# The second prompt tile's memory attention moved behind the first expert routing, which is done one head at a time

## The chip, the cores and the metric

One core of a Trainium2 chip. The core has a matmul engine (TensorE, PE), a vector engine (VectorE, DVE), an activation engine (ScalarE, ACT), a general one (GpSimd, POOL) and a sync engine (SyncE, SP) whose queue issues most plain transfers. Sixteen DMA engines move the data. The metric is the device time of one execution in microseconds (us); lower is better.

## The reference

One decoder layer, all in float32, for a prompt of 256 tokens (two tiles of 128) and a sample group of 32 tokens. After the mixer (HGRN2 and NSA heads, `w_out`, LayerNorm 1) come the two parts that the change touches:

```
# memory attention, 4 heads of 256, 256 memory tokens
q = (x @ w_q).reshape(B, T, MEM_HEADS, MEM_HD)
s = einsum('bthd,bmhd->bhtm', q, mem_k) * MEM_HD ** -0.5
p = softmax(s);  o = einsum('bhtm,bmhd->bthd', p, mem_v) @ w_o
x = layer_norm(DN_ALPHA * x + o)                       # LayerNorm 2

# PEER: 8 heads, each with two sets of 128 sub-keys, 128*128 experts
qh = (x @ w_q).reshape(n, PEER_HEADS, 2, PEER_KEY_DIM)
s = einsum('nhcd,hckd->nhck', qh, sub_keys)
s1, i1 = top_k(s[:, :, 0], 16);  s2, i2 = top_k(s[:, :, 1], 16)
top_s, j = top_k(all 256 sums s1 + s2, 16)             # 16 experts a head
h = gelu(einsum('nd,nhkd->nhk', x, u_tab[e]))
y = einsum('nhk,nhkd->nd', softmax(top_s) * h, v_tab[e])
```

## The kernel before

**The front.** The prompt's mixer, memory attention and first query group run in one written order on each engine; a planner gives every result a bank of PSUM in the order of the list of `prompt_jobs` (bank n % 8 for job n), and `copy_out` lets ACT copy the odd jobs and DVE the even ones. A job waits until its bank's previous job was copied out. The names: `x1T` is the turned input of memory attention, `mq` its queries (two halves c of 512 columns), `mqT` those turned, `mk`/`mv` memory keys and values, `ms` scores, `mpT` turned weights, `mo` outputs, `mw` the product with `w_mem_o`, `x2T` the turned input of PEER, `skeyT` the turned sub-keys, `pq`/`pqT`/`ps` PEER's queries, their turned form and scores ("a quad" of tile t and head pair q). Weights come in groups of 512 columns (2 MB) through three buffers `wbuf`, in the order of `W_GROUPS`; SP issues one when the last reader of the buffer has filled its bank.

**The peer loop.** There are 9 groups g of 32 steps (`PICK`), one group for two heads of a tile (8 for the prompt) and the last for the sample, so 288 steps n. At a step POOL gathers the 128 rows of `peer_u` that the tile's 128 tokens chose (512 KB, six slots u), DVE multiplies them with the tile's x (one custom instruction, L1289) and frees the slot. POOL gathers the rows of `peer_v` of step m into ten slots v, and PE multiplies four of them at a time (L1786), about 37 steps behind. In group 0, the first ten v gathers are issued at steps `V_EARLY` to `V_EARLY` + 9, one behind each u gather; from step 42 on each step has one u and one v gather, in this order on POOL's queue. A u gather waits until DVE is through with the step six before.

`experts(g)` on DVE is the routing of group g: 43 pieces (top 16 of the four score rows, sums, top 16 of them, index arithmetic) that end in the indices `Ei` (the gathers wait for them) and `E4` (PE turns them for the v gathers). Group 0 is routed in one go before the loop; group g+1 is routed in pieces of three between the steps k = 4 to 20 of group g, the sample's (g + 1 = 8) in pieces of four from k = 12.

**The order.** `Stream.upto` and `pace` weave the loop's steps between the rest: `SIDE` lists each later job (the other quads, the sample's whole layer) with the step by which every engine has gone through that much of the loop. Every gather of the loop waits for the first routing, and the first v gather also for `mw` of tile 1.

Of the kernel before, what the change touches and what calls it, by code (L numbers as in the profile page):

```python
# [13 lines left out]
P = 128  # L14
# [28 lines left out]
V_EARLY = 12  # L43
# [73 lines left out]
def prompt_jobs():  # L117
# [41 lines left out]
HID_STEPS = 4  # L159

# [20 lines left out]
def score_jobs(u):  # L181
# [9 lines left out]
    (quad_jobs(1, 0), 9, 10), (quad_jobs(1, 1), 13, 14), (quad_jobs(1, 2), 18, 19),  # L191
    (quad_jobs(0, 3), 23, 24), (quad_jobs(1, 3), 28, 29),
    *cmp_jobs(34),
    ([("att", 2), ("kE", 2)], 82, 83),
    ([("oin", 2), ("ost", 2)], 85, 86),
    ([("US", b) for b in range(N_SAMPLE)], 87, 91),
    ([("gs", 0), ("gs", 1), ("sc4", 0)], 92, 92),
    (key_jobs(0, 0), 93, 94), (key_jobs(0, 1), 95, 96), ([("oT", 2), ("spcT", 0)], 97, 97),
    (key_jobs(0, 2), 98, 99), ([("imp", 0), ("skT", 0, 0, 2), ("skT", 0, 1, 2)], 100, 101),
    (key_jobs(0, 3), 102, 103), ([("impj", 0)], 104, 104), ([("skT", 0, 2, 2), ("skT", 0, 3, 2)], 105, 106),  # L200
    (score_jobs(0), 107, 108), ([("sc4", 1)], 110, 110),
    ([("spT", 0, k) for k in range(4)], 114, 116), ([("spv", 0)], 120, 120),
    (key_jobs(1, 0), 120, 121), ([("spcT", 1), ("spvT", 0)], 122, 124),
    (key_jobs(1, 1), 124, 125), ([("imp", 1), ("skT", 1, 0, 2), ("skT", 1, 1, 2)], 126, 127),
    (key_jobs(1, 2), 128, 129), (key_jobs(1, 3), 130, 131), ([("impj", 1)], 131, 131),
    ([("skT", 1, 2, 2), ("skT", 1, 3, 2)], 132, 133),
    (score_jobs(1), 134, 135),
    ([("spT", 1, k) for k in range(4)], 141, 143), ([("spv", 1)], 146, 146), ([("spvT", 1)], 149, 149),
    ([("wop", c) for c in range(2)], 152, 152), ([("wo", 2, c) for c in range(2)], 153, 153),
    ([("x1T", 2, c) for c in range(2)], 158, 158),  # L210
    ([("mqp", c) for c in range(2)], 160, 160), ([("mqs", c) for c in range(2)], 161, 161), ([("mqT",)], 162, 162),
    ([("smkT", b, q) for b in range(4) for q in range(4)], 164, 175), ([("sms", 0)], 178, 178),
    ([("smpT", 0)], 182, 182), ([("smo", 0, k) for k in range(2)], 184, 185),
    ([("smkT", 4, q) for q in range(4)], 187, 189), ([("smoT", 0, k) for k in range(2)], 190, 190),
    ([("smkT", b, q) for b in range(5, 8) for q in range(4)], 191, 199), ([("sms", 1)], 202, 202),
    ([("smpT", 1)], 206, 206), ([("smo", 1, k) for k in range(2)], 208, 209), ([("smoT", 1, k) for k in range(2)], 211, 211),
    ([("mwp", c) for c in range(2)], 215, 215), ([("mw", 2, c) for c in range(2)], 216, 216),
    ([("x2T", 2, c) for c in range(2)], 221, 221),
    ([("skeyTs", q) for q in range(4)], 222, 223),
    ([("pqp", c) for c in range(2)], 223, 223), ([("pqs", c) for c in range(2)], 224, 224),  # L220
    ([("pqp", c) for c in range(2, 4)], 226, 226), ([("pqs", c) for c in range(2, 4)], 227, 227), ([("pqTs",), ("pss",)], 229, 230),
# [13 lines left out]
W_GROUPS = [("w_in", HF, ("zf", 3)), ("w_in", 2560, ("zp", 2)), ("w_in", HQ, ("zf", 7)), ("w_in", NQ, ("zq", 3)),  # L235
            ("w_in", 1024, ("zp", 0)), ("w_in", 3072, ("zp", 3)), ("w_in", 1536, ("zp", 1)),
            ("w_mem_k", 0, ("mk", 0, 1)), ("w_out", 0, ("wo", 1, 0)), ("w_out", GW, ("wo", 1, 1)), ("w_mem_k", GW, ("mk", 1, 1)),
            ("w_mem_q", 0, ("mq", 1, 0)), ("w_mem_q", GW, ("mq", 1, 1)), ("w_mem_v", 0, ("mv", 0, 1)), ("w_mem_v", GW, ("mv", 1, 1)),
            ("w_mem_o", 0, ("mw", 1, 0)), ("w_mem_o", GW, ("mw", 1, 1))] + [("peer_w_q", GW * c, ("pq", 1, c)) for c in range(4)]
WG = {(name, o // GW): n for n, (name, o, _) in enumerate(W_GROUPS)}  # L240
W_DMAS = [3 if name == "w_out" else 8 if (name, o) == ("w_in", NQ) else 1 for name, o, _ in W_GROUPS]
# [5 lines left out]
def w_value(n):  # L247

    return 16 * sum(W_DMAS[i] for i in range(n % 3, n + 1, 3))

# [45 lines left out]
def layer_kernel(nc, A, O):  # L296
# [12 lines left out]
    s_w = [sem(f"s_w{i}") for i in range(3)]  # L309
# [24 lines left out]
    u_free, v_done, e_ready, w_ready, eti_ready = (sem(n) for n in "u_free v_done e_ready w_ready eti_ready".split())  # L334
# [30 lines left out]
    wbuf = [at(f"wbuf{i}", 16 * i, [P, KC, GW]) for i in range(3)]  # L365
# [3 lines left out]
    qn, kn = at("qn", 76.5, [P, 4, T_PROMPT]), at("kn", 80.5, [P, 2, T_PROMPT])  # L369
# [2152 lines left out]
```

## Time and profile before

| | |
|---|---|
| median of 3 runs | 1339.97 us (1337.71 to 1343.52) |
| the profiled execution | 1344.55 us, of which 1342.7 us are the profile's span |
| PE busy | 851.3 us (63%) |
| DVE busy | 718.2 us (53%) |
| POOL busy | 656.4 us (49%) |
| ACT busy | 224.1 us (17%) |
| gather queue | 318.82 MB, 61.1% of the 16 engines' span |
| SP's queue | 110.46 MB, 23.8% |
| moved in all | 430.10 MB, mean 320 GB/s |
| the longest wait of POOL | 220.1 us, until 364.03 us, for the first routing |

An engine's share is an average over stages with different limits. PE leads in the front, and the gathers start only at 364 us; from there on it is another engine's turn, so each stretch has to be read by itself. Busy time of POOL is the issue of gathers, not their transfer.

### The profile page before, as it was taken

To read this page: it belongs to the slowest core of one execution; us is meant where nothing else is said; L and a number is where in the kernel's file an instruction comes from. 1 tells how busy PE (TensorE), PEld (TensorE's weight loads), DVE (VectorE), ACT (ScalarE), POOL (GpSimd) and SP (SyncE) were. 2 spreads that over 40 slices of the span, in tenths; PEclk is the share of its full clock that TensorE was granted. 3 is DMA by queue.
4 is the path that set the end of the run, shared out by engine and by line. 5 is a ranking of instruction groups with operands and counts; after the bars stand their busy time and mean duration, and the time that the engine had idled before them with its cause. 6 is when DMAs were issued, how large, how long until landed. Compare 5 with 4: busy or idle time off the path is not lost.

```text
span 1342.7 us, 12875 instructions
## 1 busy us (share of the span) xinstructions
PE 851.3 (63%) x4531; PEld 436.9 (33%) x4531; DVE 718.2 (53%) x1806; ACT 224.1 (17%) x430; POOL 656.4 (49%) x631
## 2 busy tenths in 40 slices
PE   7999899998878686758535453554553335323343
PEld 5666554455434453536213120121221111000010
DVE  1233673122686773687585783495564534944432
ACT  2211441122122332201111100120120111000000
POOL 3000100000176677766777674476573454777772
PEclk9999899999999898978657766666776776656578
DMA  6774233532399999999999999999999999999995
GB/s 222 204 224 131 59 126 113 196 130 94 120 346 410 382 392 396 394 399 366 411 406 409 407 407 331 411 411 413 413 410 398 409 395 370 400 355 377 391 386 199
DMA packets 146271, 430.10 MB, mean 320 GB/s; under 512 B 26048, under 2 KB 33664, under 8 KB 143008
## 3 DMA queue, kind: packets, MB, share of 16 engines
q0 software_dynamic: 87168, 318.82, 61.1%
q1 hardware_dynamic: 59040, 110.46, 23.8%
q8 instruction: 37, 0.61, 0.2%
q14 instruction: 26, 0.21, 0.0%
HBM read 422.31 MB, written 6.52 MB: 319 GB/s over the span
## 4 chain that ended last, share of the span: by engine, by line
PE 34%; POOL 24%; DMA 24%; issue 9%; DVE 6%; ACT 2%; SPq 0%; POOLq 0%; DVEq 0%; ACTq 0%
PE banks L1846 18%; DMA u<-in_peer_u,Ei 13%; POOL v L821 12%; POOL u L821 11%; DMA v<-in_peer_v,ETi 6%; PE banks L1786 3%; PE banks L1853 2%; DMA wbuf<-in_w_in 2%; DMA ws<-in_peer_w_q 2%; DVE u L1289 2%; PE banks L2202 1%; PE banks L2163 1%; PE banks L2010 1%; PE banks L2190 1%; DMA wbuf<-in_peer_w_q 1%
## 5 line engine op out<-in xcount | busy, mean ns | idle before, releaser
L1289 DVE CUSTOM_DVE_ANT_0 u<-u,xt 128x1024 f32<-128x1024 f32 x288 | 351.7, 1224 | 323.9 <-DMA u<-in_peer_u,Ei 319.5
L821 POOL DMA_INDIRECT u<-in_peer_u,Ei x288 | 296.2, 1029 | 428.3 <-DVE E L1268 220.1
L1786 PE MATMUL banks<-v,wz 128*32 128x512 f32 x1104 | 218.0, 913 | 315.2 <-DMA v<-in_peer_v,ETi 287.4
L821 POOL DMA_INDIRECT v<-in_peer_v,ETi x276 | 303.9, 1101 | 88.6 <-issue 81.0
L1786 PEld LDWEIGHTS banks<-v,wz 128*32 128x32 f32 x1104 | 43.1, 143 | 427.3 <-issue 407.7
L836 POOL TENSOR_TENSOR z<-z,par 128x512 f32<-128x512 f32 x2 | 2.5, 1269 | 125.7 <-ACT zs L971 125.7
L1846 PE MATMUL banks<-wbuf,x2T 128*128 128x512 f32 x128 | 58.1, 608 | 5.8 <-issue 2.7
L2202 PE MATMUL banks<-subT,w1s 128*128 128x252 f32 x256 | 58.1, 385 | 3.0 <-issue 3.0
L1846 PE MATMUL banks<-wbuf,memT 128*128 128x512 f32 x128 | 55.9, 593 | 0.0
L2202 PEld LDWEIGHTS banks<-subT,w1s 128*128 128x128 f32 x256 | 48.9, 194 | 18.3 <-issue 10.9
L1846 PE MATMUL banks<-wbuf,xT 128*128 128x512 f32 (+1 forms) x128 | 49.7, 546 | 2.0 <-DMA wbuf<-in_w_in 2.0
L1846 PEld LDWEIGHTS banks<-wbuf,x2T 128*128 128x128 f32 x128 | 24.3, 195 | 34.9 <-issue 34.9
L1846 PEld LDWEIGHTS banks<-wbuf,memT 128*128 128x128 f32 x128 | 24.1, 190 | 28.9 <-issue 28.7
L1846 PEld LDWEIGHTS banks<-wbuf,xT 128*128 128x128 f32 x128 | 24.1, 190 | 26.4 <-issue 22.4
L1853 PE MATMUL banks<-xT,wbuf 128*128 128x288 f32 x128 | 31.6, 408 | 0.0
L1846 PE MATMUL banks<-wbuf,mixT 128*128 128x512 f32 x64 | 27.9, 594 | 1.6 <-issue 1.6
L1846 PE MATMUL banks<-wbuf,mixTm 128*128 128x512 f32 x64 | 27.9, 594 | 1.4 <-issue 1.4
L1846 PE MATMUL banks<-wbuf,x1T 128*128 128x512 f32 x64 | 27.9, 593 | 1.0 <-ACT mqT L498 1.0
L917 ACT ACTIVATE gcur<-hcur 128x32 f32<-128x32 f32 x9 | 2.1, 230 | 151.0 <-DVE hcur L1289 130.4
L1853 PEld LDWEIGHTS banks<-xT,wbuf 128*128 128x128 f32 x128 | 24.2, 190 | 8.2 <-issue 1.7
L2410 PE MATMUL banks<-cst,mck 128*128 128x128 f32 x128 | 21.6, 333 | 7.4 <-DMA mck<-in_cache_mem_k 6.2
L498 ACT ACTIVATE KTm<-banks 128x512 f32<-128x512 f32 x32 | 17.5, 599 | 51.4 <-PE banks L2410 51.3
(441 smaller groups left out, 1248.1 us busy)
## 6 DMA issues: line engine op xcount, KB each, us to landing
wbuf<-in_w_in SPq DMA_DIRECT2D x4, 2048.0 KB, 16.2
wbuf<-in_peer_w_q SPq DMA_DIRECT2D x4, 2048.0 KB, 10.0
mck<-in_cache_mem_k SPq DMA_DIRECT2D x8, 1024.0 KB, 15.4
mcv<-in_cache_mem_v SPq DMA_DIRECT2D x8, 1024.0 KB, 13.0
ws<-in_peer_w_q SPq DMA_DIRECT2D x4, 2048.0 KB, 19.0
u<-in_peer_u,Ei POOLq DMA_INDIRECT x288
v<-in_peer_v,ETi POOLq DMA_INDIRECT x276, 10.6
wbuf<-in_w_mem_k SPq DMA_DIRECT2D x2, 2048.0 KB, 9.1
```

What stands on the lines that cost most here:

```text
L498: ins = nc.scalar.activation(dst, src, ACT.Copy, scale=1.0 if scale is None else scale)
L821: return nc.gpsimd.indirect_dma_start(out=dst, out_offset=None, in_=table, in_offset=bass.IndirectOffsetOnAxis(ap=index, axis=0)).then_inc ...
L836: nc.gpsimd.tensor_tensor(gate, gate, bc(hng[0:n], 1, H), ALU.mult).then_inc(s_gz, 1)
L1289: v.tensor_tensor_reduce(out=uslot[n % USLOTS][:, :], in0=uslot[n % USLOTS][:, :], in1=xt[:, g // 4, :], scale=1.0, scalar=0.0, op0=ALU.mu ...
L1786: ins = mm(psum[32 * j:32 * j + 32, c, :], wz[:, o % 2, i, j, :], vbuf(m + j)[:, GW * c:GW * c + GW], start=first, stop=last)
L1846: ins = mm(o[0:n, 0:w], xs[:, k, t0:t0 + n], wt[:, k, 0:w], start=(k == 0), stop=(k == KC - 1))
L1853: ins = mm(o[:, 0:n], wt[:, k, cols:cols + P], xs[:, k, 0:n], start=(k == 0), stop=(k == KC - 1))
L2010: ins = mm(o[:, K * i:K * i + K], qn[r, h % 4, t0:t0 + P], kn[r, br, 0:K], start=True, stop=True)
L2163: ins = mm(o[:, P * m:P * m + P], pqT[n % 2][:, m, :], skT[:, 4 * q + m, :], start=True, stop=True)
L2190: ins = tr(o[:, P * m:P * m + P], rows[:, P * n:P * n + P], ident)
L2202: ins = mm(split(o[:, 0:4 * NCB], NCB), w1s[:, n, :], part, start=(n == 0), stop=(n == 15))
L2410: ins = tr(o[:, P * m:P * m + P], mck[s % 2][:, i, P * c:P * c + P], ident)
```

## The change

1. Memory attention of tile 1 leaves the front but for the first half of its queries, `mq` (1, 0), which now stands between `skeyT` and `x2T` of tile 0. The other half, `mqT`, `ms`, `mpT`, `mo` of tile 1 are jobs of `SIDE` at steps 0 and 2, and `mw` of tile 1 at step `MW1` = 15.
2. The first quad is done as two single heads (`pqa`, `pqTa`, `psa`), and `experts(0)` as `experts(0, 0, 1)` and `experts(0, 1, 1)`. The gathers of steps 0 to 15 wait for the first head's indices and for `mq` (1, 1), whose weights lie where the u slots are.
3. `V_EARLY` goes from 12 to 18. The weights get five buffers, and several tiles move. The first group of `w_mem_o` now lies where v slots are, so those wait for `mw` (1, 1).
4. Everything of the sample stands 8 steps later. Its routing runs from step 241 to 248 in pieces of six (before: 236 to 244 in pieces of four).

```diff
-V_EARLY = 12
+V_EARLY = 18
 (prompt_jobs)
-    jobs += [("mqT", 0, k) for k in range(2)] + [("mq", 1, c) for c in range(2)]
-    jobs += [("ms", 0, k) for k in range(2)] + [("mqT", 1, k) for k in range(2)] + [("mv", 0, 0)]
-    jobs += [("ms", 1, k) for k in range(2)] + [("mv", 0, 1)] + [("mv", 1, t) for t in range(2)]
+    jobs += [("mqT", 0, k) for k in range(2)] + [("mv", 0, 0)]
+    jobs += [("ms", 0, k) for k in range(2)] + [("mv", 0, 1)] + [("mv", 1, t) for t in range(2)]
...
-    jobs += [("mpT", 1, k) for k in range(2)] + [("skeyT", q) for q in range(4)] + [("mo", 1, 0)]
+    jobs += [("skeyT", q) for q in range(4)] + [("mq", 1, 0)]
     jobs += [("x2T", 0, c) for c in range(2)]
-    return jobs + quad_jobs(0, 0) + [("mo", 1, 1)]
+    return jobs + [(name, r) for r in range(2) for name in ("pqa", "pqTa", "psa")]
 (SIDE)
-    ([("mw", 1, c) for c in range(2)], 0, 0),
-    (quad_jobs(0, 1), 1, 1), (quad_jobs(0, 2), 4, 5),
-    ([("x2T", 1, c) for c in range(2)], 7, 7),
+    ([("mq", 1, 1), ("mqT", 1, 0), ("mqT", 1, 1), ("ms", 1, 0), ("ms", 1, 1)], 0, 0),
+    (quad_jobs(0, 1), 1, 1),
+    ([("mpT", 1, k) for k in range(2)] + [("mo", 1, k) for k in range(2)], 2, 2),
+    ([("mw", 1, c) for c in range(2)], MW1, MW1),
+    (quad_jobs(0, 2), MW1 + 1, MW1 + 1), ([("x2T", 1, c) for c in range(2)], MW1 + 4, MW1 + 4),
...
-    *cmp_jobs(34),
+    *cmp_jobs(42),
...
-    ([("pqp", c) for c in range(2, 4)], 226, 226), ([("pqs", c) for c in range(2, 4)], 227, 227), ([("pqTs",), ("pss",)], 229, 230),
+    ([("pqp", c) for c in range(2, 4)], 234, 234), ([("pqs", c) for c in range(2, 4)], 235, 235), ([("pqTs",), ("pss",)], 237, 238),
 (POOL)
-                if k == 0:
+                if n == 0:
+                    pool.wait_ge(e_half, 1)
+                    filled(pool, ("mw", 0, 1))
+                    filled(pool, ("mq", 1, 1))
+                elif k == 0 or n == PICK // 2:
                     pool.wait_ge(e_ready, 2 * g + 2)
-                if n == 0:
-                    filled(pool, ("skeyT", 3))
...
 (DVE, experts(g, first, count): every tile cut to the heads asked for)
-            v.tensor_copy(Ei[:, g % 2, :], Ef[:, :]).then_inc(e_ready, 1)
-            v.tensor_copy(E4[:, :, :], bc(Ef[:, :], 1, 4)).then_inc(e_ready, 1)
+            v.tensor_copy(Ei[:, g % 2, kk], Ef[:, kk]).then_inc(e_ready if first + count == 2 else e_half, 1)
+            if first + count == 2:
+                v.tensor_copy(E4[:, :, :], bc(Ef[:, :], 1, 4)).then_inc(e_ready, 1)
 (DVE, the loop)
+                    start, last, each = (17, 24, 6) if g == NGRP - 2 else (4, 20, 3)
...
+                    if n == 6:
+                        gates(0)
 (DVE, the front)
-        copy_quad(dve, 0, 0, 0)
-        filled(dve, ("mpT", 1, 1))
-        for _ in experts(0):
-            pass
-        gates(0)
+        for r in range(2):
+            copy_first(dve, r)
+            for _ in experts(0, r, 1):
+                pass
+        mem_max(1)
...
+        stream.upto(2)
+        mem_weighted(1)
         residual("mw", 1)
         norm(1, small[:, 170:190], s_lnv, s_lnr, 4, None, None, s_ln)
-        stream.upto(36)
+        stream.upto(42)
 (PE, behind x2T of tile 0)
+        for r in range(2):
+            o = begin(("pqa", r))
+            for k in range(KC):
+                ins = mm(o[:, 0:256], x2T[0][:, k, :], wt[:, k, 256 * r:256 * r + 256], ...)
+            done(ins, ("pqa", r))
...
+            evacuated(pe, ("pqa", r))
...
+        mem_queries(1, [1])
+        turn_queries(1)
+        mem_scores(1)
+        quad(0, 1, 1)
+        pace(pe, ("mpT", 1, 0))
+        turn_mem(1)
+        mem_values(1)
         pace(pe, ("mw", 1, 0))
         all_evacuated([("mo", 1, k) for k in range(2)])
         by_tile("mw", "w_mem_o", 1)
-        quad(0, 1, 1)
         quad(0, 2, 2)
```

`copy_first(eng, r)` copies `pqa`, `pqTa` and `psa` of head r, each by the engine of its job number. The jobs from `pqa` of head 0 on are numbers 137 to 142, so ACT copies `pqa` 0, `psa` 0 and `pqTa` 1, and DVE `pqTa` 0, `pqa` 1 and `psa` 1. Of the four groups of `peer_w_q`, the second is now loaded as soon as `mq` (1, 0) is filled (before: `mw` (1, 0)); the third still follows `mw` (1, 1) and the fourth `pq` (1, 0).

## Rows read from the trace of the kernel before

**Rows 1.** The page's slices of 33.6 us: DMA share in tenths, rate
```profile
DMA  6774233532399999999999999999999999999995
GB/s 222 204 224 131 59 126 113 196 130 94 120 346 410 382 392 396 394 399 366 411 406 409 407 407 331 411 411 413 413 410 398 409 395 370 400 355 377 391 386 199
```

**Rows 2.** Windows: busy of PE, PEld, DVE, ACT, POOL; clock; DMA share; GB/s
```profile
320.00:340.00 20.00, 16.06 (x70) 10.68 (x69) 8.93 (x16) 3.87 (x9) 0.00 (x0) 0.91 0.00 0
...
400.00:420.00 20.00, 16.89 (x55) 8.18 (x55) 13.19 (x32) 3.58 (x6) 13.82 (x13) 1.00 1.03 402
...
1160.00:1180.00 20.00, 6.95 (x32) 1.28 (x32) 16.01 (x37) 1.51 (x2) 16.04 (x14) 0.59 0.98 370
1180.00:1200.00 20.00, 7.28 (x32) 1.35 (x32) 8.78 (x16) 0.23 (x1) 15.74 (x15) 0.59 0.97 352
```

**Rows 3.** Chain that ended last, 224 to 366 us: start, us, what
```profile
254.86 13.97 PE banks L1846 x32
268.83 3.45 PE banks L2095 x16
272.28 0.87 PE banks L2085 x8
...
305.84 3.81 PE banks L2132 x32
...
310.37 13.98 PE banks L1846 x32
```

**Rows 4.** Timeline of PE, front and first group: start, us, line
```profile
279.86 3.62 PE L2095 MATMUL banks<-KTp,mqT 128*128 128x256 f32 x16
...
325.05 1.91 PE L2145 MATMUL banks<-cst,skey 128*128 128x128 f32 x16
...
331.81 1.85 PE L1839 MATMUL banks<-cst,xt 128*128 128x128 f32 x8
335.48 7.11 PE L1846 MATMUL banks<-wbuf,x2T 128*128 128x512 f32 x16 [1.82 <-DVE x2T L517]
...
388.12 8.77 PE L1846 MATMUL banks<-wbuf,x2T 128*128 128x512 f32 x16 [2.66 <-issue]
```

**Rows 5.** Timeline of DVE: first routing, steps 5 and 15, the sample's routing
```profile
346.80 0.88 DVE L1228 MAX8 tv<-sc 128x8 f32<-128x128 f32 x4 [2.01 <-ACT sc L498]
...
362.85 0.18 DVE L1267 CAST Ei<-Ef 128x32 int32<-128x32 f32 x1
...
379.67 1.21 DVE L1289 CUSTOM_DVE_ANT_0 u<-u,xt 128x1024 f32<-128x1024 f32 x1
...
401.38 1.22 DVE L1289 CUSTOM_DVE_ANT_0 u<-u,xt 128x1024 f32<-128x1024 f32 x1
...
1141.85 0.87 DVE L1228 MAX8 tv<-scs 128x8 f32<-128x128 f32 x4
```

**Rows 6.** Timeline of POOL: first u gather, first and third v gather
```profile
364.03 1.06 POOL L821 DMA_INDIRECT u<-in_peer_u,Ei  x1 [220.11 <-DVE E L1268]
...
384.39 1.36 POOL L821 DMA_INDIRECT v<-in_peer_v,ETi  x1 [0.30 <-issue]
...
391.83 1.94 POOL L821 DMA_INDIRECT v<-in_peer_v,ETi  x1 [0.30 <-issue]
```

**Rows 7.** Windows of 5 us around the first gathers
```profile
355.00:360.00 5.00, 5.00 (x13) 2.28 (x12) 4.72 (x17) 1.72 (x3) 0.00 (x0) 1.00 0.66 193
...
385.00:390.00 5.00, 2.34 (x8) 1.10 (x7) 4.93 (x18) 3.02 (x9) 4.08 (x4) 0.81 0.85 267
...
395.00:400.00 5.00, 3.44 (x17) 1.94 (x16) 4.90 (x15) 1.19 (x2) 3.77 (x5) 1.00 0.87 284
```

**Rows 8.** Timeline of PE: the sample's last weights and scores
```profile
1109.74 3.64 PE L1821 MATMUL banks<-ws,x2Ts 128*32 128x512 f32 x16 [9.92 <-DMA ws<-in_peer_w_q]
1119.41 3.64 PE L1821 MATMUL banks<-ws,x2Ts 128*32 128x512 f32 x16 [6.03 <-DMA ws<-in_peer_w_q]
...
1129.84 1.06 PE L2482 MATMUL banks<-skTs,pqTs 128*32 128x128 f32 x32
```

More of the change, by code:

```diff
@@ L211 @@
[L211 to L216, printed above, removed]
@@ new lines @@
+    ([("smkT", b, q) for b in range(5, 8) for q in range(4)], 199, 207), ([("sms", 1)], 210, 210),
+    ([("smpT", 1)], 214, 214), ([("smo", 1, k) for k in range(2)], 216, 217), ([("smoT", 1, k) for k in range(2)], 219, 219),
+    ([("mwp", c) for c in range(2)], 223, 223), ([("mw", 2, c) for c in range(2)], 224, 224),
+    ([("x2T", 2, c) for c in range(2)], 229, 229),
+    ([("skeyTs", q) for q in range(4)], 230, 231),
+    ([("pqp", c) for c in range(2)], 231, 231), ([("pqs", c) for c in range(2)], 232, 232),
@@ L247, in w_value @@
 def w_value(n):
-    return 16 * sum(W_DMAS[i] for i in range(n % 3, n + 1, 3))
+    return 16 * sum(W_DMAS[i] for i in range(n + 1) if W_BUF[i] == W_BUF[n])
 def s_value(n):
@@ L615, in copy_quad, with copy_first @@
         copy_out(eng, ("ps", t, q), sc[:, t, 4 * q:4 * q + 4, :], split(bank(("ps", t, q)), P))
+    def copy_first(eng, r):
+        two = slice(2 * r, 2 * r + 2)
+        for name, dst in (("pqa", pqst[:, two, :]), ("pqTa", pqT[0][:, two, :]), ("psa", sc[:, 0, two, :])):
+            copy_out(eng, (name, r), dst, split(bank((name, r))[:, 0:256], P))
     @block.sync
@@ L635, in weights @@
             w = ZC - 3 * GW if (name, o) == ("w_in", 3072) else w
-            dst, src, done = wbuf[n % 3], A[name][0], s_w[n % 3]
-            if n >= 3:
-                filled(sp, W_GROUPS[n - 3][2])
+            b = W_BUF[n]
+            dst, src, done = wbuf[b], A[name][0], s_w[b]
+            held = [i for i in range(n) if W_BUF[i] == b]
+            if held:
+                filled(sp, W_GROUPS[held[-1]][2])
             if name == "w_out":
@@ L717, in _ @@
         weights(11)
+        filled(sp, ("pv", 1))
+        sp.wait_ge(s_kvout, 192)
         weights(12)
+        weights(14)
         weights(13)
+        weights(15)
         for c in range(2):
@@ L733, in _ @@
                 evacuated(sp, ("mv", c, t))
-        sp.dma_start(O[10][0, 0].rearrange("(t p) h d -> p t (h d)", p=P), mvt[:, :, :]).then_inc(s_mkout, 16)
+        for t in range(2):
+            sp.dma_start(O[10][0, 0, P * t:P * t + P].rearrange("p h d -> p (h d)"), mvt[t][:, :]).then_inc(s_mkout, 16)
         weights(18)
@@ L1246, in experts @@
                 yield
-            yield from best16([(cv[:, r], cj[:, r], cand[:, r]) for r in range(2)])
-            V(v.tensor_tensor(texp[:, :, :], cv[:, :, :], cv[:, :, 0:1].to_broadcast([P, 2, 16]), ALU.subtract), s_tmx)
+            yield from best16([(cv[:, r], cj[:, r], cand[:, r]) for r in heads])
+            V(v.tensor_tensor(texp[:, hh, :], cv[:, hh, :], cv[:, hh, 0:1].to_broadcast([P, count, 16]), ALU.subtract),
+              s_tmx if first + count == 2 else None)
             yield
-            flat = cj[:, :, :].rearrange("p h k -> p (h k)")
@@ L2164, in quad @@
             done(ins, ("ps", t, q))
-        all_evacuated([("skeyT", q) for q in range(4)])
-        quad(0, 0, 0)
-        mem_values(1, [1])
+        all_evacuated([("skeyT", q) for q in range(4)] + [("x2T", 0, c) for c in range(2)])
+        wt = landed(WG["peer_w_q", 0])
+        for r in range(2):
+            o = begin(("pqa", r))
+            for k in range(KC):
+                ins = mm(o[:, 0:256], x2T[0][:, k, :], wt[:, k, 256 * r:256 * r + 256], start=(k == 0), stop=(k == KC - 1))
+            done(ins, ("pqa", r))
+            o = begin(("pqTa", r))
+            evacuated(pe, ("pqa", r))
+            for m in range(2):
+                ins = tr(o[:, P * m:P * m + P], pqst[:, 2 * r + m, :], ident)
+            done(ins, ("pqTa", r))
+            o = begin(("psa", r))
+            evacuated(pe, ("pqTa", r))
+            for m in range(2):
+                ins = mm(o[:, P * m:P * m + P], pqT[0][:, 2 * r + m, :], skT[:, 2 * r + m, :], start=True, stop=True)
+            done(ins, ("psa", r))
+        mem_queries(1, [1])
[5 more added lines that the diff above has]
+        mem_values(1)
         pace(pe, ("mw", 1, 0))
```

218 lines of the change are left out of this document (107 added, 111 removed).

## The prediction

> **What bounds the kernel now.** I read the page's slices first: from 201 to 369 us the DMA engines are busy to half or less, and from 369 us to the end they are full [rows 1]. The windows of 20 us sharpen it. Between 320 and 340 us nothing is moved at all, while PE is 16 of 20 us busy; from 400 us on the engines are full at 402 GB/s; and behind the sample's last transfer, at 1160 to 1200 us, POOL is busy 15.7 to 16 of 20 us with 14 or 15 gathers and the rate is only 352 to 370 [rows 2]. So there are two kernels: a front in which PE's chain decides, and a loop in which bytes (or, late, POOL's issue) decide. The chain of waits says the same: in the front one PE block follows the other [rows 3]. A microsecond cut from the front is therefore worth a microsecond only if the DMA engines have gathers to do in it. I keep two books: when the first gather goes out, and how long the engines then stand without work.
>
> One gather is 128 rows of 4096 bytes, 524,288 bytes; at the full rate near 0.41 MB/us (the better slices of rows 1) that is 1.28 us. A weight group of 2 MB is 5.1 us.
>
> **Step 1, the front gets shorter.** From the chain ahead of `x2T` of tile 0 go `mq` of tile 1 (13.97 us, and about 1 us of waiting ahead of it), `mqT` (0.87) and `ms` (3.45) [rows 3]: 19.3 us. `mw` of tile 0 started at 310.37 and ran 13.98, so it ends at 305.1 instead of 324.35. The norm behind it hid `skeyT`, `mpT` and half of `mo`; now `skeyT` (1.9, rows 4) and `mq` (1, 0) (half of 13.97) take 8.8 us, which is more than the 7.5 us from 324.35 to the old `x2T` at 331.81. `x2T` starts at 313.9, and `pqa` 0 at 317.6 (old: 335.48) [rows 4]. The weights for this order are in time: no group is wanted less than 14 us after its buffer is free, and 2 MB are 5.1 us of DMA.
>
> **Step 2, the first head.** `pqa` 0 is 8 products of 256 columns, as `ms` at 279.86 was: 3.6 us for 7.11 [rows 4]. From the end of the old quad's queries (342.6) to DVE's first operation (346.80) were 4.2 us of copies, transposes and scores; for half the columns I take 2.9. DVE starts at 324.1. The old routing took from 346.80 to 363.03, 16.2 us [rows 5]. About 1.4 of it are small instructions whose length does not halve; the rest halves, and each dependent pair now has less to hide its gap: 9.4 us (bounds 8.1, a plain half, and 11). The first indices stand at 333.5.
>
> **Step 3, what the first gather really waits for.** It also needs `mq` (1, 1). On PE that stands behind `psa` of head 1, and `pqa` of head 1 is copied out by DVE, on whose queue that copy stands behind the whole routing of head 0. So PE waits from about 327 to 334, and `psa` 1 is done 2.3 us after the indices, at 335.8. Then come the 7 us of `mq` (1, 1). PE has idled by then; the block at 388.12, behind such a pause, took 8.77 us instead of 7.11 [rows 4], in a window whose granted clock was 0.81, so partly at 1.2 GHz instead of 2.4 [rows 7]; I take 8.8. That gives 344.6, and with 0.9 of waking POOL the first gather goes out at 345.5, against 364.03 [rows 6]: 18.5 us earlier. Without this wait it would be 29 us.
>
> **Step 4, the slots stand still.** Six gathers are 7.7 us of DMA. DVE is in the second head's routing until 345.9, then waits for `ms` of tile 1, which needs the copies of `mq` (1, 1), its transposes (0.87) and 3.6 us of products: 350.8. Two row maxima, the loop's steps 0 and 1, and the weighting of tile 1's softmax take it to 355.8, steps 2 to 4 to 359.6. There it waits for PE, which turns `E4` for the v gathers and makes the quad (0, 1), the input of the second routing, behind `ms`: 350.8 + 7.1 + 4.2 = 362. From step 5 on DVE interleaves the second routing; the ten steps from 379.67 to 401.38 took 21.7 us before [rows 5] and take the same, so step 12 ends at 381.4 and step 15 comes at 386.7. On PE behind the quad: `mpT` 0.9, copies 0.8, `mo` 3.8, copies 0.7, `mw` 14.0 (rows 3), from 362 to 382.4. POOL's first v gather needs both (step 18 of u, six behind step 12, and `mw` (1, 1)), which are ready together: 382.6. Until then only 18 u gathers, 23 us of DMA, are on offer in the 36 us from 346.4. The engines stand still for 13.5 us (bounds 8 and 20). In the kernel before, `mw` of tile 1 lay under DVE's routing and cost nothing; the cover is gone, and the LayerNorm behind it, which ran while the first gather was on its way, now falls into the loop. Its few microseconds on DVE are covered, because the third `peer_w_q` group and the first v gathers are queued just then.
>
> **Step 5, the ledger.** I compare when both kernels have moved the same: 28 u gathers, 10 v gathers and the last three `peer_w_q` groups. That is 48.6 + 15.3 us of DMA. Before, it began at 355.7 with the second group; it lost 2.4 us until the first gathers flowed (share 0.66 in the first window) and 4.8 us between 385 and 400, where the rate was 267 to 288 GB/s for 410 [rows 7]: 426.8. After, the second group is loaded in the idle front; 346.4 + 13.5 + 48.6 + 10.2 (the third group, and the fourth which is still owed) + 2.4 for the dip = 421.1. The lead is 5.7 us. The dip is a choice between 0 and 4.8. In the old one DVE was 4.9 of 5 us busy [rows 7] and an issue on POOL took 1.36 to 1.94 us instead of 1.06 [rows 6]; the new v gathers meet the end of the same routing, with a 2 MB transfer from SP's queue to fill it, so I take half.
>
> The Trainium skill's page SBUF — State Buffer, section "SBUF: two separate sides", says that a GpSimd-issued DMA starves when a two-port VectorE instruction locks it out of the ports through which it writes descriptors. The rows of that stretch agree in kind, 1.9 us for an issue beside a busy DVE. By that rule the new kernel, which issues its first six gathers beside the second head's routing and all v gathers beside the second group's, would pay the whole dip, and the lead would be 3.3 us.
>
> **Step 6, the rest of the loop.** 318 MB of gathers remain bound by bytes or issue, and the lead is handed on. The sample's work comes 8 steps later, so 16 gathers go from the stretch with gathers alone (352 to 370 GB/s, rows 2) to a full one: 16 times 0.1 us, 1.7 us gained. Against it, the sample's routing gets 7 steps instead of 9: DVE needs 16.2 us and 7 times 1.25, 25.0 us, for 7 steps, which take 18.7 at the pace of 15 gathers in 20 us [rows 2]; it falls 6.3 us behind where over 9 steps it fell 3.5. Six slots hide much of that; I charge 1.5. The other moves (buffers, five semaphores, the sample's indices) add no instruction, and the two waits on old output transfers (`s_stout`, `s_mkout`) are for things landed long before. Together 0.
>
> **Sum.** 5.7 and 0.2, so 6 us less: 1344.55 would become 1338.5 in a profiled execution. That execution lay 4.6 us above the median of the runs, and the difference carries over: 1340.0 - 6.0 = 1334.0. About 0.5% (6.7 us) is what a measurement of this kernel can tell from no change.
>
> **The rivals.**
> *The whole front is gained.* If the stand-still of step 4 is mostly filled, because DVE frees slots sooner or `mw` comes early, the 18.5 us of step 3 come through: 1321.5. For it speaks that DMA is free in the front; against it that only six slots exist and none is freed before `ms` of tile 1. Chance 0.2.
> *The change moves the stand-still only.* The engines lose 13.5 us in a hole instead of waiting in the front; with its upper bound of 20 the lead is gone: 1340. Chance 0.17.
> *The sample's routing comes too late (slower).* Its scores are ready at step 238 and DVE wants them at 241. Before, PE made them at 1129.84, behind waits of 9.92 and 6.03 us for weights [rows 8], and DVE began six steps on, at 1141.85 [rows 5]: 11 us of margin. Three steps leave half of that, 5 us. If PE's weights come later against the gathers than that, DVE stops, no u slot is freed, and POOL's one queue stops with it; a repeat of the 16 us wait costs 16 - 6: 1350. It decides from 5 us of lateness on. Against it: DVE and PE are held by the same full DMA. Chance 0.13.
> *My forecast*, a lead of 2 to 11 us (1329 to 1338), has the other 0.5.
>
> The range takes in the first rival's end and most of the last one's: 1321 to 1346. Faster by over 0.5% are the first rival and over half of my case: 0.49. Within 0.5% are the rest of mine and the second: 0.34. Slower: 0.17.
>
> **What the profile after would show.** Right: the first u gather near 345, right behind the end of `mq` (1, 1) and some 10 us behind the first half `Ei`; a hole in the DMA share between 352 and 382; the first v gather near 383 with `mw` (1, 1); DMA full from there. Wrong: a first gather near 335 (step 3), a share near 1 from 350 on (step 4), or, at step 241, DVE idle ahead of the sample's first maximum. The prediction fails if the lead at the tenth v gather is not handed on to the end.

## The result: 1.2% slower

| | before | after |
|---|---|---|
| median | 1339.55 us (4 runs, 1337.71 to 1343.52) | 1357.94 us (4 runs, 1351.63 to 1365.66) |
| the profiled execution | 1344.55 us, span 1342.7 | 1355.74 us, span 1353.9 |
| first u gather | 364.03 us | 344.17 us |
| DVE at step 32 of the loop | 442.6 us | 426.0 us |
| DVE at step 36 | 451.1 us | 456.4 us |
| DVE at the last step (287) | 1281.3 us | 1292.8 us |

The ratio is 1.012 with a 95% interval of 1.008 to 1.0159. The prediction was 1334.0, faster, in 1321 to 1346: wrong in sign and outside its range.

The table already says where to look. The lead of 20 us at the first gather was real, 16.6 us of it were still there at step 32, and four steps later it had turned into a loss of 5. Here is what answers to the rows of before. First the page's slices of 33.8 us (DMA share in tenths, rate):

```profile
DMA  6774234541699499999999999999999999999995
GB/s 228 192 219 133 61 125 170 204 154 62 222 342 373 157 408 411 395 384 409 347 374 406 408 407 405 345 411 411 415 411 412 397 409 395 384 348 396 391 375 210
```

Beside [rows 1] one digit stands out: a 4, with 157 GB/s, in the fourteenth slice (440 to 474 us), behind slices that are full. The front's hole at 320 us was there before. The new one is a hole in the loop. The windows (columns as in [rows 2]) show it:

```profile
380.00:400.00 20.00, 5.13 (x7) 2.19 (x7) 18.94 (x46) 0.20 (x1) 12.18 (x13) 0.58 0.96 362
400.00:420.00 20.00, 14.95 (x51) 7.31 (x49) 10.73 (x19) 5.18 (x12) 15.14 (x13) 1.00 0.99 375
...
440.00:460.00 20.00, 17.02 (x57) 8.51 (x55) 7.16 (x18) 4.39 (x7) 4.87 (x3) 1.00 0.24 76
...
1180.00:1200.00 20.00, 7.28 (x32) 1.37 (x32) 18.30 (x47) 1.51 (x2) 16.04 (x14) 0.61 0.97 357
```

Between 440 and 460 us the engines move 76 GB/s (before: 365), POOL issues 3 gathers, DVE is 7 of 20 us busy, and PE 17 of 20. With the window behind it (312 GB/s, before 404) that is 7.8 MB in 40 us where the kernel before moved 15.4: 18.6 us at 0.41 MB/us, enough to turn the lead into the loss. Sixty microseconds earlier PE was 5 of 20 us busy, at a granted clock of 0.58. The window at 1180 is as good as before: the end of the kernel is not the place.

The timeline of PE (columns as in [rows 4]) covers the front and the rest of the quads:

```profile
311.88 1.04 PE L1865 MATMUL banks<-cst,xt 128*128 128x128 f32 x8
314.68 3.69 PE L2191 MATMUL banks<-wbuf,x2T 128*128 128x256 f32 x16 [1.77 <-DVE x2T L523]
...
331.53 0.66 PE L2196 MATMUL banks<-cst,pqst 128*128 128x128 f32 x2 [7.37 <-DVE pqst L506]
...
333.75 9.52 PE L1872 MATMUL banks<-wbuf,x1T 128*128 128x512 f32 x16
...
394.92 9.71 PE L1872 MATMUL banks<-wbuf,x2T 128*128 128x512 f32 x16 [14.87 <-DMA wbuf<-in_peer_w_q]
...
453.16 0.33 PE L1796 MATMUL banks<-cst,w 128*128 128x128 f32 x1 [0.65 <-DVE w L1322]
...
467.69 1.97 PE L2230 MATMUL banks<-cst,subg 128*128 128x128 f32 x16
```

To be seen: `x2T` and `pqa` of head 0 near 314; the wait for DVE's copy of `pqa` 1; `mq` (1, 1) in 9.52 us (7.0 for half of the 13.97 of [rows 3]; the granted clock is 0.74 in the window from 320 to 340); the wait of 14.87 us for the third `peer_w_q` group; and the first page of the sample turned at 467.69 (before: 445.05).

DVE and POOL at the hole:

```profile
330.89 0.17 DVE L1291 CAST Ei<-Ef 128x16 int32<-128x16 f32 x1
...
452.81 0.29 DVE L1322 TENSOR_TENSOR w<-gcur,Wg 128x128 f32<-128x128 f32 x1 [24.47 <-ACT gcur L933]
```

```profile
344.17 1.06 POOL L837 DMA_INDIRECT u<-in_peer_u,Ei  x1 [200.30 <-PE banks L1872]
...
380.82 0.94 POOL L837 DMA_INDIRECT v<-in_peer_v,ETi  x1 [1.88 <-issue]
...
454.52 1.68 POOL L837 DMA_INDIRECT u<-in_peer_u,Ei  x1 [18.28 <-DVE hcur L1314]
```

DVE stands for 24.47 us ahead of the product with the gates (`w`) at step 33, and the row names ACT's Gelu (`gcur`) as what ended the wait. In ACT's own timeline, the Gelu is late because of where it stands:

```profile
449.23 0.60 ACT L504 ACTIVATE pqst<-banks 128x512 f32<-128x512 f32 x1 [6.27 <-PE banks L1872]
450.64 0.60 ACT L504 ACTIVATE pqT<-banks 128x512 f32<-128x512 f32 x1 [0.81 <-PE banks L2178]
451.26 1.28 ACT L933 ACT_TABLE_LOAD   x1
452.55 0.23 ACT L933 ACTIVATE gcur<-hcur 128x32 f32<-128x32 f32 x1
```

`SIDE` has quad (0, 3) at steps 32 and 33, so ACT copies that quad's queries and turned queries before it goes on to the Gelu of step 32. Its input, the products of steps 0 to 31, was complete at 426.0; ACT reached it at 452.5, because PE made the quad only then. The chain of what ended last says it in one piece:

```profile
366.08 13.99 PE banks L1872 x32
380.08 14.60 DMA wbuf<-in_peer_w_q
...
394.92 9.73 PE banks L1872 x16
...
411.54 7.12 PE banks L1872 x16
...
442.33 6.88 PE banks L1872 x16
...
450.64 0.60 ACT pqT L504
451.26 1.28 ACT L933
452.55 0.24 ACT gcur L933
452.81 0.30 DVE w L1322
```

From 366 to 453 us the new kernel is bound by PE's queue: `mw` (1, 1), the wait for a weight group, and the quads, one after the other. I had counted from 382 us on as bound by bytes.

### The profile page after: what moved, and what is told of

It is laid out like the page before. It is cut to its first block, busy times and chain, and to the rows that moved or that the text cites. A ratio compares the mean times of both kernels' runs of the same rounds, so it can differ in the third digit from the quotient of the medians.

```text
span 1353.9 us, 12919 instructions
## 1 busy us (share of the span) xinstructions
PE 856.5 (63%) x4547; PEld 440.3 (33%) x4547; DVE 721.2 (53%) x1817; ACT 222.5 (16%) x431; POOL 650.1 (48%) x631
## 4 chain that ended last, share of the span: by engine, by line
PE 33%; DMA 27%; POOL 24%; issue 9%; DVE 6%; ACT 1%; SPq 0%; POOLq 0%; DVEq 0%; ACTq 0%
PE banks L1872 18%; DMA u<-in_peer_u,Ei 15%; POOL v L837 12%; POOL u L837 10%; DMA v<-in_peer_v,ETi 5%; PE banks L1812 3%; PE banks L1879 2%; DMA ws<-in_w_out 2%; DMA wbuf<-in_w_in 2%; DMA ws<-in_peer_w_q 2%; DVE u L1314 1%; DMA wbuf<-in_peer_w_q 1%; PE banks L1847 1%; POOL slv L837 1%; PE banks L2036 1%
## 5 line engine op out<-in xcount | busy, mean ns | idle before, releaser
L837 POOL DMA_INDIRECT u<-in_peer_u,Ei x288 | 292.7, 1016 | 426.1 <-PE banks L1872 200.3
L1872 PE MATMUL banks<-wbuf,x2T 128*128 128x512 f32 x112 | 52.0, 620 | 17.5 <-DMA wbuf<-in_peer_w_q 14.9
L2230 PE MATMUL banks<-cst,subg 128*128 128x128 f32 x128 | 19.1, 311 | 10.7 <-ACT subg L1093 10.7
## 6 DMA issues: line engine op xcount, KB each, us to landing
u<-in_peer_u,Ei POOLq DMA_INDIRECT x288, 10.2
```

The lines of the kernel that those rows point to most:

```text
L837: return nc.gpsimd.indirect_dma_start(out=dst, out_offset=None, in_=table, in_offset=bass.IndirectOffsetOnAxis(ap=index, axis=0)).then_inc ...
L1872: ins = mm(o[0:n, 0:w], xs[:, k, t0:t0 + n], wt[:, k, 0:w], start=(k == 0), stop=(k == KC - 1))
L2230: ins = tr(o[:, P * m:P * m + P], rows[:, P * n:P * n + P], ident)
```

## The experiments

The first runs tell three theories apart. A: PE's queue of quads binds behind the loop's start. B: the sample's later steps and its tighter routing. C: POOL's wait of 5.93 us for `pq` (1, 1) at 429 us. Ratios are to the kernel before in runs on the same chip; "lead" is DVE's step in the trace against the kernel before.

**1. The last three quads later** (`e1_quads_late`)

```diff
-    ... (quad_jobs(1, 2), MW1 + 13, MW1 + 14),
-    (quad_jobs(0, 3), MW1 + 17, MW1 + 18), (quad_jobs(1, 3), MW1 + 21, MW1 + 22),
+    ... (quad_jobs(1, 2), 36, 36),
+    (quad_jobs(0, 3), 38, 38), (quad_jobs(1, 3), 40, 40),
```

> The changed kernel with the quads (1, 2), (0, 3) and (1, 3) at steps 36, 38 and 40 instead of 28 to 37, so that PE turns the first group's weights w (step 34) ahead of three quads instead of behind two of them. Theory A (PE's queue): in the changed kernel DVE stood at step 35 until PE had turned w at 453 us, and POOL 18.3 us behind it; here PE reaches that turn near 432 us, u gather 40 goes out near 436 instead of 454.5, and the time falls by 12 to 20 us, to 1338 to 1346 (ratio to the kernel before 0.998 to 1.004). Theory B (the sample's 8 later steps and its tighter routing cost the time): no change, ratio 1.008 to 1.016. Theory C (POOL's own wait for pq (1, 1) at its first page fetch): no change either, since that wait stays.

Measured: 1351.11 us (1346.65 to 1353.57, 6 runs), ratio 1.0067 (1.004 to 1.0093). The loop's step came as theory A said (`w` was turned at 435.0, u gather 40 went out at 437.2), but the time lies above its 1338 to 1346. The hole was not closed but moved. DVE's wait for the Gelu fell to 6.01 us and the lead at step 40 was 19 us; then DVE waited for `ETi`, whose turn on PE stood behind the quads, and POOL for a page's buffer:

```profile
469.49 0.84 DVE L1336 CAST ETi<-banks 32x32 int32<-32x32 f32 x4 [15.69 <-PE banks L1791]
```

```profile
472.03 1.40 POOL L837 DMA_INDIRECT sub<-in_cache_k_cmp,idx  x1 [13.70 <-ACT subg L1093]
```

**2. The sample's routing started earlier, in smaller pieces** (`e2_sample_routing`)

```diff
-                    start, last, each = (17, 24, 6) if g == NGRP - 2 else (4, 20, 3)
+                    start, last, each = (15, 24, 5) if g == NGRP - 2 else (4, 20, 3)
```

> The changed kernel with the sample's routing from step 239 on in pieces of five instead of from 241 in pieces of six. Theory B: the tight routing starves the u slots, so the time falls by 5 to 11 us, to 1347 to 1353. Theory A: it is hidden, within 3 us of the changed kernel (ratio to the kernel before 1.008 to 1.016).

Measured: 1355.57 us, ratio 1.0121 (1.0085 to 1.0157): no effect.

**3. The first two pages fetched later** (`e3_first_pages`), which takes POOL's wait for `pq` (1, 1) away

```diff
-        cmp_at = [36, 38, 47] + ...
+        cmp_at = [40, 41, 47] + ...
```

> The changed kernel with the first two page fetches of the sample, for which POOL waits until pq (1, 1) is filled, at steps 40 and 41 instead of 36 and 38. Theory C: POOL's queue behind that wait is the loss, so the time falls by 6 us or more. Theory A: the 5.9 us wait goes, and DVE's wait for PE's turned w takes it over: u gather 40 still near 454, time within 2 us of the changed kernel. Theory B: no change.

Measured: 1357.16 us, ratio 1.0111 (1.0076 to 1.0147). Gather 36 went out earlier, at 422.9, but gather 40 at 453.5, as before. The 5.9 us of POOL are not the loss: C is out.

**4. The kernel before, with only the sample 8 steps later** (`e6_before_sample_later`)

```diff
-    *cmp_jobs(34),
+    *cmp_jobs(42),
 (and every later job of SIDE 8 steps on)
-        cmp_at = [28, 30, 39] + ...
+        cmp_at = [36, 38, 47] + ...
 (the sample's routing in pieces of six from step 241)
```

> The kernel before with one part of the change alone: everything of the sample 8 steps later, with its page fetches, and its routing in pieces of six from step 241. Theory B: slower by 6 to 16 us (ratio 1.005 to 1.012). Theory A: as the kernel before, ratio 0.998 to 1.003.

Measured: 1343.86 us, ratio 1.0011 (0.9988 to 1.0034). With run 2, B is out: this part costs nothing that can be measured.

**5. Head 1 copied by ACT alone** (`e4_head1_on_act`)

```diff
         two = slice(2 * r, 2 * r + 2)
+        if r == 1:
+            if eng is nc.scalar:
+                for name, dst in (("pqa", ...), ("pqTa", ...), ("psa", ...)):
+                    filled(eng, (name, r))
+                    release(eng, nc.scalar.activation(dst, ..., ACT.Copy), (name, r))
+            return
```

> The changed kernel, with the three copies of the second head (pqa, pqTa, psa of head 1) on ACT instead of two of them on DVE; it tests step 3 of the prediction, in which the copy behind DVE's first routing holds PE for 7 us and mq (1, 1) then runs at the low clock. If step 3 was right, mq (1, 1) starts near 325 instead of 333.75, takes 7 us instead of 9.5, and the first gather goes out near 333.5, some 10 us earlier than 344.17; DVE's loop still waits for the second head's routing. Theory A (PE's queue behind the loop is what bounds from 380 to 470 us) expects the quads to end up to 10 us earlier than 463 and a time of 1346 to 1351, if the wait for the third peer_w_q group does not grow by what was gained; a rival (the landing of that group is tied to the bytes of the gathers ahead of it) expects that wait to grow to 20 us or more and a time within 3 us of 1357.

Measured: 1350.91 us (1340.24 to 1353.91, 10 runs), ratio 1.0055 (1.0021 to 1.0088).

```profile
327.52 7.03 PE L1878 MATMUL banks<-wbuf,x1T 128*128 128x512 f32 x16
...
388.73 9.98 PE L1878 MATMUL banks<-wbuf,x2T 128*128 128x512 f32 x16 [17.39 <-DMA wbuf<-in_peer_w_q]
...
461.74 1.97 PE L2236 MATMUL banks<-cst,subg 128*128 128x128 f32 x16
```

`mq` (1, 1) started 6.2 us earlier and took 7.03 us instead of 9.52; the first gather went out at 335.46, 8.7 us earlier (about 10 were expected). The time lies in theory A's range. Step 3 of the prediction described this wait rightly. But the wait for the weights grew to 17.39 us, and DVE still stood 24.22 us for the Gelu: of 8.7 us gained in the front 6 arrived at the first page (of the sample's compression, turned on PE).

**6. Tile 1's quads first** (`e7_tile1_first`)

```diff
-QUADS = [(0, 0), (0, 1), (0, 2), (1, 0), (1, 1), (1, 2), (0, 3), (1, 3)]
+QUADS = [(0, 0), (0, 1), (1, 0), (1, 1), (0, 2), (1, 2), (0, 3), (1, 3)]
 (SIDE: x2T of tile 1 at 16, the quads from (1, 0) on at 18, 21, 25, 28, 32, 36)
```

> The changed kernel, with PE's order of quads (0,1), (1,0), (1,1), (0,2), (1,2), (0,3), (1,3) at steps 1, 18, 21, 25, 28, 32, 36: tile 1's first two quads need the first two peer_w_q groups, which are long there, so that the third one lands beside them. Theory A expects the 14.9 us wait of PE at 380 to fall to under 4, the last quad to end near 450 instead of 463, the hole in the DMA share at 440 to 460 to shrink to less than half, and a time of 1344 to 1350. A rival, that PE's queue is bound by its own work from there on and the wait is only slack, expects the last quad at 460 or later and 1355 to 1359.

Measured: 1357.46 us, ratio 1.0115 (1.007 to 1.0161). The wait for weights was gone, and PE waited for LayerNorm 2 of tile 1 instead:

```profile
389.19 1.97 PE L1863 MATMUL banks<-cst,xt 128*128 128x128 f32 x8 [8.29 <-DVE xt L1225]
```

(0, 3) still stood at step 32, ahead of the Gelu, and the hole remained, with POOL waiting 14.24 us. My expectation of 1344 to 1350 was wrong: taking one wait of PE away gained 2.5 us at the first page.

**7. Both, with the steps fitted** (`e8_both`): runs 5 and 6 together, and

```diff
-MW1 = 15, V_EARLY = 18
+MW1 = 13, V_EARLY = 16
 (SIDE: x2T of tile 1 at 14, the quads from (1, 0) on at 16, 19, 22, 25, 36, 41)
```

> The edits of both kernels before, with mw (1) two steps earlier (step 13), the quads at steps 1, 16, 19, 22, 25, 36, 41 and the v gathers 16 steps behind the u gathers instead of 18. Theory A expects the gains to add: the first gather near 334, PE never over 5 us at a wait for weights, no stretch of 5 us with a DMA share under 0.6 after 380, and a time of 1330 to 1341, so below the kernel before or level with it. If the two gains are one and the same (what is gained ahead of the third group is lost to its landing) the time is 1345 to 1350.

Measured: 1333.95 us (1329.09 to 1338.19, 6 runs) against 1341.68, ratio 0.993 (0.9894 to 0.9967): faster than the kernel before. Windows, columns as before:

```profile
420.00:440.00 20.00, 15.40 (x59) 7.54 (x60) 15.31 (x44) 4.24 (x7) 11.18 (x10) 0.91 0.83 319
440.00:460.00 20.00, 14.57 (x89) 7.68 (x87) 13.78 (x40) 9.49 (x13) 13.96 (x14) 1.00 0.91 307
```

The rate from 440 to 460 us is 307 GB/s instead of 76. The time is in theory A's range, but one of its signs failed: from 435 to 440 us the DMA share was still 0.36. A smaller hole is left. DVE's wait for the Gelu is 2.56 us, and the longest that POOL has left there is 6.31 us, for the first v product, which stood behind quad (0, 3). The first page is turned at 451.11. I didn't try `MW1`, `V_EARLY` and the two late quads one by one; their shares are open, and so is how much of the gain over runs 5 and 6 they are.

**8. The kernel before, with only the first routing done by head** (`e9_before_by_head`; `experts` by head, head 1 copied by ACT, the gathers 0 to 15 on the first half of the indices; memory attention stays ahead)

> The kernel before, with only the first routing done one head at a time (the second head's copies on ACT, the first 16 gathers on the first head's indices) and nothing else moved: the second prompt tile's memory attention stays ahead of x2T. Its first gather should go out some 11 us earlier, at 352 to 353 instead of 364.03. Theory A (it is the moved memory attention that fills PE's queue, not the routing by head) expects a time of 1333 to 1341, the lead being what the engines move until the second head's indices are there, at most six gathers or 7.7 us. The rival that the routing by head costs the loop as much as it gives expects 1342 or more.

Measured: 1348.58 us (10 runs), ratio 1.0031 (0.9997 to 1.0064). The first gather went out at 354.2, 9.8 us earlier, and that was lost four steps on:

```profile
384.72 0.84 DVE L1332 CAST ETi<-banks 32x32 int32<-32x32 f32 x4 [9.80 <-PE banks L1787]
```

PE was in `mw` (1, 1) and in quad (0, 1), which itself waited 7.56 us for the second group of weights. DVE's lead of 2.6 us at step 0 became 6.5 us of lateness at step 8. Theory A's 1333 to 1341 was wrong, and the rival's 1342 or more right: with memory attention left where it was, earlier gathers alone meet PE's queue too. So the moved memory attention isn't the only thing that fills it. No run moves memory attention without the routing by head, so their shares in the loss are open.

**9. and 10. Can the backlog be hidden by order alone?** (`e10_loop_first`, `e13_loop_first_pages_late`; the second adds only the last line)

```diff
 (SIDE: quad (1, 2) at 38, (0, 3) at 41, (1, 3) at 42)
-        cmp_at = [36, 38, 47] + [STEP["subT", ...] + 4 for f in range(3, 8)]
+        cmp_at = [36, 38, 51] + [STEP["subT", ...] + 4 for f in range(3, 8)]
 (the second: fourth and fifth page at 54 and 55)
```

> The changed kernel with only three quads moved behind the loop's own steps on PE and ACT: (1,2) at step 38, behind the first v product, (0,3) at 41, behind the turn of E4, (1,3) at 42; the third page of the sample's compression is fetched at step 51 instead of 47. The copy of head 1 on DVE, the low-clock blocks and the 14.9 us wait for the third peer_w_q group stay. Refined theory A (what costs is that the loop's Gelu on ACT at step 32, w on PE at 34, the v product at 37 and E4 at 40 stand behind quads, not that PE as such is late) expects DVE's wait ahead of the weights w at 6 us instead of 24.47, no wait for ETi over 5 us, no stretch of 10 us with a DMA share under 0.6 after 390, and a time of 1338 to 1347. A rival (the PE backlog of some 15 us has to be paid in any order, as the first kernel with late quads seemed to say) expects 1350 to 1354, with the hole at the pages, behind 460 us.

> The changed kernel with its three late quads at steps 38, 41 and 42 and the third to fifth page fetched at steps 51, 54 and 55: the copy of head 1 on DVE, the low-clock blocks and the 14.9 us wait for the third peer_w_q group all stay. In the kernel with the quads alone POOL waited 22.93 us for the first page's copy at 474.81 us, when DVE was 19 us ahead of the kernel before at step 44. Theory A expects that wait under 6 us, the lead at step 48 at 8 us or more instead of -6.5, and a time of 1338 to 1346. The rival (15 us of PE backlog must be paid at some wait) expects 1350 or more and names the next wait.

Measured: 1357.0 us, ratio 1.0124 (1.0063 to 1.0185), and 1360.24 us, ratio 1.012 (1.007 to 1.0171). My refined theory, that only the Gelu, w, E4 and the first v product had to stand ahead of the quads, fell. Run 9 led by 19 us still at step 44, and then:

```profile
474.81 0.94 POOL L837 DMA_INDIRECT sub<-in_cache_k_cmp,idx  x1 [22.93 <-ACT subg L1093]
```

The next page wants a buffer whose page ACT has not copied, because ACT stands behind the last quad. With the pages later too, the wait goes to the v slots, which PE frees:

```profile
464.56 0.96 POOL L837 DMA_INDIRECT v<-in_peer_v,ETi  x1 [9.41 <-PE banks L1813]
...
489.01 0.94 POOL L837 DMA_INDIRECT v<-in_peer_v,ETi  x1 [14.60 <-PE banks L1813]
```

The rival written beside it was right: the backlog is paid at some wait, whichever comes first.

**11. and 12. The fast version with (0, 3) at step 38** (`e11_both_quad38`), **and its pages at 52 and 53** (`e12_both_pages_late`)

```diff
 (SIDE, both)
-    (quad_jobs(0, 3), 36, 36), (quad_jobs(1, 3), 41, 41),
+    (quad_jobs(0, 3), 38, 38), (quad_jobs(1, 3), 41, 41),
 (the second: fourth and fifth page at 52 and 53, before 46 and 48)
```

> The kernel with both edits (head 1 on ACT, tile 1's quads first, mw (1) at step 13) with one step changed: quad (0,3) at step 38 instead of 36, so that the first v product (step 37) stands ahead of it on PE. In the kernel with both edits POOL waited 6.31 us for that product at 438.4 us and the DMA share was 0.36 and 0.72 from 435 to 445. Refined theory A expects that wait under 1 us, both shares over 0.9, and a time 3 to 6 us below that kernel's 1333.95, so 1328 to 1331. The rival (the next wait, for a page's buffer or the ETi, takes its place) expects 1332 to 1336.

> The kernel with both edits and quad (0,3) at step 38, with one thing more: the fourth and fifth page of the sample's compression, which POOL fetched at steps 46 and 48, are fetched at 52 and 53 (PE wants the fourth at 56). In that kernel POOL waited 10.41 us at 454.28 us for ACT to have copied the first page, which stood on ACT behind the last quad. Theory A, now with its last link named (PE's late quads hold ACT's page copies, those hold POOL's fetch, and that holds every gather behind it), expects this wait under 2 us, a DMA share over 0.9 from 430 to 470, and 1327 to 1333 against 1337.64. The rival (the wait is replaced by one for v slots or for the fetch itself) expects 1334 to 1339.

Measured: 1337.64 us, ratio 0.9968 (0.994 to 0.9996), and 1334.64 us, ratio 0.9947 (0.9918 to 0.9976), 12 runs each. In the first POOL waited 10.41 us for the page instead of 6.31 for the product; in the second 7.91 us for a v slot. Neither is better than run 7, and the three intervals overlap. Theory A's ranges (1328 to 1331, 1327 to 1333) were both missed; the second run lies in its rival's, the first above both. Here too a wait was moved, not removed.

**All runs side by side.** PE turns the sample's first page when its backlog of quads is worked off (runs 4 and 8 are left out: they change the kernel before):

| kernel | first page | span of the profile | span less page |
|---|---|---|---|
| 7. both | 451.11 | 1334.2 | 883.1 |
| 12. both, pages late | 453.43 | 1333.1 | 879.7 |
| 11. both, quad 38 | 454.15 | 1336.8 | 882.7 |
| 5. head 1 on ACT | 461.74 | 1342.9 | 881.2 |
| 6. tile 1 first | 465.17 | 1352.3 | 887.1 |
| 3. first pages | 466.70 | 1356.9 | 890.2 |
| after | 467.69 | 1353.9 | 886.2 |
| 2. sample's routing | 467.71 | 1353.6 | 885.9 |
| 1. quads late | 471.91 | 1351.7 | 879.8 |
| 9. loop first | 474.68 | 1352.6 | 877.9 |
| 10. and pages | 477.21 | 1360.2 | 883.0 |

Over 26 us of difference in the first page, the rest of the kernel takes 878 to 890 us. Each of these is one execution. So where the page comes later the kernel ends later, to within 12 us. The kernel before, whose page stands 8 steps earlier in the loop, has 445.05 and 897.7.

## Why the prediction was wrong, step by step

**Step 1, the front**: right. `x2T` started at 311.88 (predicted 313.9), `pqa` 0 at 314.68 (317.6).

**Step 2, the first head**: right. DVE's routing ran from 321.16 to 331.06, 9.9 us (predicted 9.4); the indices stood at 331.1 (333.5).

**Step 3, the first gather waits for `mq` (1, 1)**: right, and run 5 shows the mechanism by removing it. PE idle until 331.53, the block 9.52 us (8.8), the first gather 344.17 (345.5).

**Step 4, the slots stand still**: right in place, too dear in price. `mw` (1, 1) ended at 380.05 and the first v gather went out at 380.8 (382.6 for both). I had 13.5 us of idle engines; the windows of 5 us from 350 to 380 have a DMA share of 0.75 to 0.96, but rates of 351, 333, 270, 220, 253 and 243 GB/s, 8.4 MB where 410 GB/s would have moved 12.3: 9.6 us lost, within my bounds of 8 and 20. The engines didn't stand idle: they ran at part rate. The next window, to 385, has 240 GB/s, another 2.1 us.

**Step 5, the ledger**: the lead was larger than I said, 15.4 us at u gather 28 (411.4 against 426.8), though the fourth weight group was still owed, 5.1 us of it. The Trainium skill's SBUF — State Buffer, section "SBUF: two separate sides", says that GpSimd can't write the descriptors of its DMAs while VectorE runs a two-port instruction; if DVE's work here is of that kind, which no row shows, the v gathers beside it should have paid the whole dip. The rows differ in part. In the window from 380 to 400 us DVE was 18.94 of 20 us busy, and 13 issues took 12.18 us, 0.94 each, at 362 GB/s; before, with DVE 19.66 of 20 us busy, they took 15.05 us for 13, at 309 GB/s. A busy DVE alone doesn't make an issue long here. The rates compare less well than the issues, since the 2 MB group of SP's queue is in the new window.

**Step 6, "the lead is handed on"**: this is the step that failed, and the assumption behind it, "318 MB of gathers remain bound by bytes or issue". I followed PE to 382.4 us and stopped there. Behind that point six quads of 10.2 us each, 61 us, and the loop's own products stood on PE: a term that I had put at nothing. In the kernel before PE began these six at 374.25 us and was through at 440.9, and DVE's longest waits there were the two of 2.5 us for gathers. But the room was small: step 32, at which the Gelu of group 0 stands, came at 442.6 on DVE, 1.7 us behind the end of the last quad. So a lead of DVE over PE had nowhere to go, even with PE on time (I read this from the rows; no run shows it by itself). And PE was later, too. What had changed:

- Quad (0, 1), which used to stand behind `mw` (1, 1), now stands ahead of it. So PE reached the end of the same work at 380.05 instead of 374.25, 5.8 us later.
- The third `peer_w_q` group goes into the buffer that `mw` (1, 1) frees. Before, quad (0, 1) stood between and hid the landing: (0, 2) began at 374.25 without a wait, 11.7 us behind the end of `mw`. Now nothing stands between, and the group lands among the gathers: 14.87 us of waiting. I had written "The weights for this order are in time: no group is wanted less than 14 us after its buffer is free", which holds for the front and was wrong for this one, wanted at once.
- Behind the pause the block of (0, 2) took 9.71 us instead of 7.03. The granted clock was 0.50 from 395 to 400 us, the lower of its two levels (1.2 and 2.4 GHz), and 0.98 from 400 to 405. Before, it was the block of (1, 0) that was long, 8.77 us for 7.11 now, so that the clock cost 1.0 us net.

The first two make the 20.7 us by which PE was late at the start of (0, 2); at the first page it was 22.6. The loop then meets PE's queue wherever it first needs it: through ACT at the Gelu (after), at `ETi` (run 1), at a page's buffer (runs 1, 9 and 11) or at a v slot (runs 10 and 12). The Trainium skill's PSUM — Partial Sum Buffer, section "Engine vs sequencer instructions", says that ScalarE's queue is strictly first in, first out; the trace agrees: the Gelu, with its input complete since 426.0, ran at 452.55, behind the copy at 450.64.

What the step says of bytes held once the quads were through. In the four stretches of 200 us from 480 to 1280 us the new kernel moved 391, 392, 409 and 387 GB/s, the kernel before 393, 395, 409 and 380. Only from 440 to 480 us do they differ, 194 against 385. So the rest of the loop handed on what it got, and that was a loss.

Two sums of the prediction don't come out. With 0.49 for faster, the chances of its four cases leave 0.38 within 0.5% and 0.13 slower, not 0.34 and 0.17. And a gather at 352 to 370 GB/s takes 0.14 to 0.21 us more than the 1.28 at the full rate, so the 16 that change place are worth 2.2 to 3.4 us, not 1.7; neither touches the sign.

The rivals: "The change moves the stand-still only" came nearest, a lead that is used up in a second hole, but I had placed that hole at 352 to 382 and it lay at 440 to 460. The slower rival, the sample's routing, had the sign and the wrong place; runs 2 and 4 refute it. That it too named a loss is luck. That PE could still be the bound inside the loop was no rival of mine at all, though the windows of [rows 2] had PE at 16.89 of 20 us busy from 400 to 420 us.

## What to carry to other kernels

When a stage is started earlier, follow every engine's queue until the old order is restored, not only until the resource that is busiest reads full: an engine that was 84% busy from 400 to 440 us had no room to make up 20. Work that is moved ahead of a transfer's wait takes that wait's cover with it. When moving an instruction past a wait only makes another wait appear, at the same lateness, stop reordering and look for the work or the idle time that makes the engine late: here a copy on the wrong engine and a weight group without cover. Taken away one at a time they gave 1.0055 and 1.0115; together, and with the steps fitted to them, they took the ratio from 1.012 to 0.993.

## What the runs showed that I had not expected

- A 2 MB group of weights that SP issues beside gathers was waited for 14.87 us (17.39 in run 5), against 5.1 us at the full rate; the listing of transfers from 360 to 400 us has 14.6 us from issue to landing, beside 5.4 for u gathers and 8.5 for v gathers.
- Six u slots were not enough to fill the engines while DVE routed: its steps 8 to 14 came 2.2 us apart, and each freed one slot. From 365 to 380 us the DMA share was 0.75 to 0.83 but the rate only 220 to 253 GB/s. With 5.4 us from issue to landing that is two or three gathers in flight (an estimate). So the share overstates what is moved when few are.
- The same block of 16 products took 7.0 to 7.1 us in a row of quads, and 8.5 to 10.0 us behind pauses of 7 to 17 us (8.53 behind 7.56 in run 8, 9.71 behind 14.87, 9.98 behind 17.39 in run 5). That is 1.5 to 3 us over and above the pause. The length of the pause alone doesn't settle it: behind 2.66 us the block took 8.77 us in the kernel before and 7.11 in the changed one.
